# Low parts of W_in on VectorE, more of the convolution's additions on GpSimd

**Profiler page.** How to read it: one execution, slowest core, us unless ns; L and a number is a source line. 1 busy time by engine, 2 the same in 40 slices (tenths; PEclk the granted TensorE clock), 3 DMA queues, 4 the chain that set the end, 5 groups by cost and what they waited for, 6 DMA issues and landing times.

```text
span 1082.8 us, 13490 instructions
## 1 busy us (share of the span) xinstructions
PE 933.9 (86%) x4446; PEld 766.9 (71%) x4446; DVE 877.2 (81%) x974; ACT 622.4 (57%) x592; POOL 262.3 (24%) x284
## 2 busy tenths in 40 slices
PE   4999999791699983979999999999999999999710
PEld 3788888570468872768888888888888888888500
DVE  6279998979647875989898989898988989898248
ACT  7245353530232222747878787878787878887223
POOL 2158688350001101032212121212121111111000
PEclk8999999996889985889999999999999999999865
DMA  8211111131116242789999999999999999999466
GB/s 262 84 53 35 37 35 59 26 112 39 74 43 233 107 175 85 239 295 391 375 390 375 395 382 398 389 386 387 382 384 373 386 380 385 375 385 349 158 271 232
DMA packets 66299, 268.63 MB, mean 248 GB/s; under 512 B 15215, under 2 KB 28015, under 8 KB 40601
## 3 DMA queue, kind: packets, MB, share of 16 engines
q1 hardware_dynamic: 56761, 250.36, 61.9%
q0 software_dynamic: 9504, 17.85, 4.3%
HBM read 254.09 MB, written 30.86 MB: 263 GB/s over the span
## 4 chain that ended last, share of the span: by engine, by line
PE 81%; DVE 8%; issue 4%; ACT 3%; DMA 2%; SPq 0%; DVEq 0%; POOLq 0%; POOL 0%; ACTq 0%
PE ps L1021 11%; PE ps L1023 11%; PE ps L1022 11%; PE ps L899 8%; PE ps L1035 6%; PE ps L1036 6%; PE ps L1037 6%; PE ps L779 5%; PE ps L780 5%; PE ps L781 5%; PE ps L1010 3%; DVE arena L1496 2%; DVE ps L1155 2%; PE ps L1042 1%; PE ps L954 1%
## 5 line engine op out<-in xcount | busy, mean ns | idle before, releaser
L704 ACT ACTIVATE big<-arena 128x2048 fp32r<-128x2048 f32 x192 | 363.1, 1914 | 70.6 <-PE ps L1037 36.9
L1431 DVE TENSOR_TENSOR low<-arena,big 128x2048 fp32r<-128x2048 f32 x126 | 285.2, 2286 | 39.9 <-ACT big L704 37.2
L1021 PE MATMUL ps<-big,ring 128*128 128x512 f32 x512 | 205.5, 401 | 2.4 <-DVE ring L1436 2.4
L1023 PE MATMUL ps<-big,ring 128*128 128x512 f32 x512 | 201.2, 393 | 0.0
L1431 DVE TENSOR_TENSOR big<-arena,big 128x2048 fp32r<-128x2048 f32 x66 | 151.0, 2289 | 18.1 <-ACT big L704 14.7
L1155 DVE SCALAR_TENSOR_TENSOR ps<-arena,cols,ps 128x512 f32<-128x512 f32 (+1 forms) x174 | 137.2, 788 | 6.0
L1021 PEld LDWEIGHTS ps<-big,ring 128*128 128x128 f32 x512 | 97.0, 189 | 22.6 <-DVE ring L1436 2.8
L1023 PEld LDWEIGHTS ps<-big,ring 128*128 128x128 f32 x512 | 96.8, 189 | 22.5
L899 PE MATMUL ps<-big,ring 128*128 128x512 f32 (+1 forms) x432 | 104.7, 402 | 8.4 <-ACT arena L591 3.9
L1035 PE MATMUL ps<-big,hT 128*128 128x512 f32 x256 | 103.0, 402 | 8.9 <-DVE hT L1446 8.9
L779 PE MATMUL ps<-big,ring 128*128 128x512 f32 (+1 forms) x288 | 104.0, 361 | 0.4 <-DVE big L1119 0.4
(11 more groups left out here) (228 smaller groups left out, 1409.2 us busy)
## 6 DMA issues: line engine op xcount, KB each, us to landing
arena<-in_w_eg SPq DMA_DIRECT2D x64, 1024.0 KB, 7.6
arena<-in_w_eu SPq DMA_DIRECT2D x64, 1024.0 KB, 7.0
arena<-in_w_ed SPq DMA_DIRECT2D x64, 1024.0 KB, 7.2
arena<-in_x_prompt SPq DMA_DIRECT2D x16, 512.0 KB, 5.4
y_in<-y_scratch SPq DMA_DIRECT2D x8, 1024.0 KB, 12.7
arena<-in_w_in SPq DMA_DIRECT2D x12, 512.0 KB, 3.6
arena<-in_w_out SPq DMA_DIRECT2D x8, 512.0 KB, 4.0
x_scratch<-arena SPq DMA_DIRECT2D x8, 512.0 KB, 2.6
```

The lines of the kernel that those rows point to most:

```text
L704: act.activation(we_h[n % RING], raw[n % RING], ACT.Copy).then_inc(high_done, 1)
L1021: pe.matmul(out, part_h[b][:, k, :], wh[:, q, :], start=(k == 0), stop=False)
L1023: ins = pe.matmul(out, part_l[b][:, k, :], wh[:, q, :], start=False, stop=(k == KD - 1))
L1431: dve.tensor_tensor(we_l[n % RING], raw[n % RING], we_h[n % RING].bitcast(F32), ALU.subtract).then_inc(low_done, 1)
```

**Old kernel.**

- time, median of 3 (lowest to highest): 1084.33 us (1083.77 to 1084.92)
- the profiled execution: its own time, its span: 1084.51 us, 1082.8 us
- PE, DVE, ACT, POOL busy: 933.9, 877.2, 622.4, 262.3 us
- W_in: end of the last chunk's product: 204.77 us
- PE busy and granted clock, 240 to 260 us: 3.79 of 20 us, 0.73
- PE busy and granted clock, 260 to 280 us: 12.47 of 20 us, 0.68
- low part of a W_in chunk on POOL: 2.42 us
- low part of a W_out row block on DVE (same size): 1.16 us
- tap on DVE of 512, 606 columns: 0.79, 0.89 us

**Reference program.**

```python
z = rms_norm(x, norm1_g) @ w_in            # 1024 -> 512 (pooling) + 512 (value) + 512 (gate)
v = value * sigmoid(gate)                  # GLU
h = depthwise_conv(v, width=31) + bias     # 4 blocks of 128 channels
y_conv = swish(layer_norm(h))
y_pool = (trailing_mean(u) - u) @ pool_lin * pool_scale   # windows of 2, 4, 8 and 16 tokens
x = x + concat(y_pool, y_conv) @ w_out + b_out
x = x + hier_moe(rms_norm(x))
```

**Change tried.** VectorE, not GpSimd, makes the low parts of W_in's chunks from the third on: one ahead of the first GLU, then one after the first tap and one after the seventeenth of each channel block, the last among the taps behind part A. Channel block 1 is now added up by ScalarE and GpSimd in all its later 606 columns, and channel block 2 in the first 300 of them; VectorE keeps the other 306 of block 2 (part C, added up in PSUM) and all of block 3. So VectorE's taps in the output stage are those of block 3 alone. The table by chunk is filled anew, and waits follow the new semaphore.

```diff
-        CUT = BANK + 400
+        CUT = BANK + 300
         PART = {"A": (0, BANK), "B": (BANK, HW_), "C": (CUT, HW_)}
-        HELPED = [(0, BANK, HW_), (1, BANK, CUT)]
-        help_n = {2: (0, 6), 3: (0, 7), 4: (0, 7), 5: (0, 7), 6: (0, 3), 7: (1, 10), 8: (1, 10), 9: (1, 10)}
+        HELPED = [(0, BANK, HW_), (1, BANK, HW_), (2, BANK, CUT)]
+        help_n = {2: [(0, 9)], 3: [(0, 9)], 4: [(0, 9)], 5: [(0, 3), (1, 6)], 6: [(1, 9)], 7: [(1, 9)],
+                  8: [(1, 6), (2, 3)], 9: [(2, 14)], 10: [(2, 13)]}
...
             def load_w_in(j):
-                if j >= 3:
+                if j >= 5:
+                    sp.wait_ge(wl_later, j - 4)
+                elif j >= 3:
                     sp.wait_ge(wl_done, j - 2)
...
             for j in range(1, NCH):
-                pe.wait_ge(wl_done, j + 1)
+                if j >= 2:
+                    pe.wait_ge(wl_later, j - 1)
+                else:
+                    pe.wait_ge(wl_done, j + 1)
...
                 if t == 2:
                     pe.wait_ge(yp_dve, 3)
-                    pe.wait_ge(conv_done, 3)
-                    pe.wait_ge(help_done, 2 * TAPS)
+                    pe.wait_ge(conv_done, 2)
+                    pe.wait_ge(help_done, 3 * TAPS)
                     ln_mean(1)
                     ln_mean(2)
...
-            glu(0)
-            taps(TAPS, ("A", 0))
-            glu(1)
-            taps(TAPS, ("A", 1))
-            glu(2)
-            taps(TAPS, ("A", 2))
-            glu(3)
-            taps(TAPS, ("A", 3))
+            def w_low(j):
+                dve.wait_ge(wh_done, j + 1)
+                dve.tensor_tensor(part_l[j % 2], w_raw[j % 3].rearrange("p (k n) -> p k n", k=KD),
+                                  part_h[j % 2].bitcast(F32), ALU.subtract).then_inc(wl_later, 1)
+
+            w_low(2)
+            for c in range(NC):
+                glu(c)
+                taps(1, ("A", c))
+                w_low(2 * c + 3)
+                taps(16, ("A", c))
+                w_low(2 * c + 4)
+                taps(TAPS - 17, ("A", c))
...
-            taps(9, ("B", 2))
+            taps(6, ("C", 2))
+            w_low(11)
+            taps(4, ("C", 2))
             ln_center(0)
-            taps(5, ("B", 2))
+            taps(9, ("C", 2))
             difference(0)
-            taps(7, ("B", 2))
+            taps(12, ("C", 2))
             difference(1)
-            taps(8, ("B", 2))
+            taps(6, ("B", 3))
             difference(2)
-            taps(2, ("B", 2))
+            taps(2, ("B", 3))
             ln_normal(0)
...
-            taps(10, ("B", 3))
+            taps(4, ("B", 3))
...
                 if t == 0:
                     pooled_sample()
-                    taps(TAPS - 10, ("B", 3))
-                    dve.wait_ge(conv_step, steps[0])
-                    dve.engine_nop().then_inc(conv_done, 1)
-                    taps(10, ("C", 1))
-                if t == 1:
-                    taps(TAPS - 10, ("C", 1))
+                    taps(TAPS - 12, ("B", 3))
                     dve.wait_ge(conv_step, steps[0])
                     dve.engine_nop().then_inc(conv_done, 1)
...
             for step_j in range(1, NCH):
-                if step_j + 1 < NCH:
-                    w_low(step_j + 1)
                 if step_j in help_n:
-                    additions(*help_n[step_j])
+                    for h, n in help_n[step_j]:
+                        additions(h, n)
                 if step_j >= 10:
                     windows(POOL_ORDER[step_j - 10])
```

More of the change, by code:

```diff
@@ L278, in trunk_kernel @@
         prod_done, help_done, win_done, wl_dve = map(sem, ("prod_done", "help_done", "win_done", "wl_dve"))
-        fix_done, mixc_high, mixc_low = map(sem, ("fix_done", "mixc_high", "mixc_low"))
+        fix_done, mixc_high, mixc_low, wl_later = map(sem, ("fix_done", "mixc_high", "mixc_low", "wl_later"))
         zeros_set, yp_dve = sem("zeros_set"), sem("yp_dve")
@@ L388, in load_w_out @@
                 if k < 3:
-                    sp.wait_ge(wl_done, NCH + k - 2)
+                    sp.wait_ge(wl_later, NCH + k - 4)
                 elif k == 3:
@@ L415, in _ @@
             sp.wait_ge(xtr_done, NT)
-            sp.wait_ge(help_done, 2 * TAPS)
+            sp.wait_ge(help_done, 3 * TAPS)
             sp.wait_ge(var_done, 1)
@@ L432, in _ @@
                 if t == 4:
-                    sp.wait_ge(conv_done, 3)
-                    sp.wait_ge(help_done, 2 * TAPS)
+                    sp.wait_ge(conv_done, 2)
+                    sp.wait_ge(help_done, 3 * TAPS)
                     sp.wait_ge(st_tr, 2)
-                    sp.wait_ge(wl_done, NCH + len(POOL_WO))
+                    sp.wait_ge(wl_done, 2 + len(POOL_WO))
                     sp.wait_ge(wl_dve, len(DVE_WO))
@@ L557, in pool_in @@
                 act.activation(u_ext[:, g, PS + SEQ + PS:UW], dec, ACT.Copy).then_inc(u_done, 1)
-            made = [0, 0]
+            made = [0, 0, 0]
             def products(h, n):
@@ L566, in products @@
                     if h:
-                        act.wait_ge(help_done, TAPS)
+                        act.wait_ge(help_done, h * TAPS)
                 for j in range(made[h], made[h] + n):
@@ L596, in ln_square @@
                 if n == 0:
-                    act.wait_ge(help_done, 2 * TAPS)
+                    act.wait_ge(help_done, 3 * TAPS)
                 act.activation(sq[n][:, :, 0:w], hc[:, :, hc_at(tok):hc_at(tok) + w], ACT.Square).then_inc(sq_done, 1)
@@ L618, in _ @@
                 if step_j in help_n:
-                    h, n = help_n[step_j]
-                    products(h, n + (made[h] == 0))
+                    for h, n in help_n[step_j]:
+                        products(h, n + (made[h] == 0))
                 if j == 8:
@@ L928, in _ @@
             out_conv(1)
-            pe.wait_ge(wl_done, NCH + len(POOL_WO))
+            pe.wait_ge(wl_done, 2 + len(POOL_WO))
             pe.wait_ge(wl_dve, len(DVE_WO))
@@ L1150, in taps @@
                         j = at_tap.get((part, c), 0)
-                        run = hc[:, c, a:b] if part == "C" else acc_ps[:, 0:b - a]
+                        run = acc_ps[:, 0:b - a]
                         if j:
@@ L1596, in windows @@
                 pool.sem_inc(win_done, 1)
-            added = [0, 0]
+            added = [0, 0, 0]
             def additions(h, n):
```

**Predicted.** The prediction took GpSimd's additions and windows, then VectorE's normalization, to hold up TensorE's first output product, with VectorE's taps holding TensorE later. Gains of 10.5 against 8 gave about 2.3 us less, 1082.0 us; range 1076 to 1088.

**Effect.** Slower: a run takes 0.51% more time than it did.

The changed kernel takes 1089.93 us (median of four runs, 1088.33 to 1090.84) against 1084.2 us: the ratio is 1.0051, 95% interval 1.0036 to 1.0066. It is slower by 5.7 us; 1082.0 was forecast. The profiled execution took 1089.08 us, its span is 1087.3 us (1082.8 before).

A forecast was written before the change was run, and what follows sets the result against it.

The forecast's parts named there:

- GpSimd's ninety additions end near 187 us: GpSimd before the first windows: sixty additions at 1.535 us, thirty at 0.85, about 5 us besides, from 63.8 to 187 us.
- a line through two widths: Estimate of 0.85 us per 300-column GpSimd addition, taken from the profile rows for 606 and 400 columns.
- Handing over: On GpSimd's line of additions: about 5 us for two changes of channel block and waits on ScalarE.
- The windows then take 9.5 us, and VectorE stands 6 us before the first difference: GpSimd's first windows end near 197 us instead of 184.7; VectorE idles some 6 us before its first difference.
- From there to the end of the normalization: 24 us (197 to 221): On VectorE: short taps, the other differences and the normalization follow, ending near 221 us instead of 211.4.
- TensorE's first output product moves by as much, and 1.5 us return: TensorE's first output product moves by 9.5 us; about 1.5 us return because the first residual addition had waited for taps.
- Gains of 10.5 us: Time won in the output stage, from fewer VectorE taps, a closed TensorE gap and an earlier clock rise: 10.5 against 8.
- those listed (3.3, 4.44, and 1 to 1.5 us): Fewer taps before the third output product, 3.3; TensorE's wait before the means gone, 4.44; earlier clock rise, 1 to 1.5.
- The low parts fit into VectorE's waits for TensorE: VectorE during the W_in projection: its ten low parts fit into waits for TensorE, and its own taps finish early enough.
- The strongest way to slower: the additions run 5 us late, 1087 us: ScalarE's products held up delay GpSimd's additions 5 us, the normalization as much: 1087 us; slower by over 0.2% had chance 0.24.

**Why the prediction was wrong.**

Forecast were 1082.0 us, 2.3 us less than before; measured were 5.7 us more. The mechanism was forecast, a loss on GpSimd and VectorE against a gain behind it; the loss was put too low.

The main cause: the third set of additions (thirty of 300 columns) stands on GpSimd ahead of the first windows, the sliding sums of the pooling. These came 17.4 us later, VectorE stood idle for 10.1 us at the first difference that it makes of them, and the first normalization, behind it in VectorE's order, ended 18.0 us late. With those thirty additions cut to 8 columns, which leaves out that part of the convolution, the kernel took 1077.04 us; its ratio to the kernel before was 0.9928 instead of 1.0051. With the order on VectorE alone altered, so that twenty taps come ahead of the first difference and the normalization ahead of the second and third, it took 1083.59 us, a ratio of 0.9985.

The low parts moved alone, without the additions, took 1089.88 us, a ratio of 1.0039 (1.0024 to 1.0054), which is not told apart from the whole change. That is not the way in which the whole change got slow: alone they put the normalization off by 3.9 us, not 18.0, and that run has none of the gains of 11.4 us to set against it. Their part in the changed kernel is that seven of GpSimd's additions ran into them, which made that line some 4.7 us longer.

- *GpSimd's ninety additions end near 187 us.* This step failed, in the size of its terms: they ended at 192.7. Sixty long ones took 96.0 us, 1.60 each where 1.535 had been read off a trace in which VectorE made no low parts. Thirty short ones took 28.6, or 0.95 each where a line through two widths had given 0.85. Handing over cost 5.1 us, as assumed, so ScalarE's products were not the reason. With the low parts moved alone, thirty long additions took 49.0 us instead of 46.05 (the sum of their five groups in each timeline): an addition that ran into a low part on VectorE was slowed. In the changed kernel six of the sixty took 2.05 to 2.10 us, each beside a low part, and all others 1.25 to 1.52; these six account for the 3.9 us above the forecast of 92.1. Of the thirty short ones only one took longer (1.59 us, the others 0.71 to 0.86). So the line through two widths was itself too low, by about 2.3 of the 3.1 us that they ran over.
- *The windows then take 9.5 us, and VectorE stands 6 us before the first difference.* The 9.5 us were right; it stood 10.1 us, since the windows ended at 202.1 instead of 197.
- *From there to the end of the normalization: 24 us (197 to 221).* Measured: 27.2 us (202.2 to 229.4). The copy behind the first difference took 1.90 us (0.17 before) and the third difference 3.14 (1.30), each while GpSimd was busy. So the normalization moved by 18.0 us, not 9.5.
- *TensorE's first output product moves by as much, and 1.5 us return.* That it moves by as much was right (17.9 us for 18.0), and the 1.5 us did return: the second product began 19.3 us late, the first residual addition 17.8. But 1.4 us had been lost just before, a term that the forecast did not have: TensorE began its first product at half clock and took 7.22 us instead of 5.78.
- *Gains of 10.5 us.* Near in total, but not by its terms: those listed (3.3, 4.44, and 1 to 1.5 us) add up to 8.7 to 9.2, and 10.5 comes out only if the 1.5 us that return are counted a second time, having been taken off the loss already. Without that the forecast would have been about 1083.3 us. Measured: 4.8 us ahead of the third output product, 4.8 up to the means, and 1.8 in the means, which ran at a granted clock of 1.00 instead of 0.69 (3.45 us for 5.30): 11.4 us in all.
- *The low parts fit into VectorE's waits for TensorE.* In part: moved alone, they put the normalization off by 3.9 us and cost 0.39% (0.24% to 0.54%). Of the 3.9 us, 1.7 are a copy behind the third difference, which took 1.90 us (0.17 before) beside a sum of GpSimd.
- *The strongest way to slower: the additions run 5 us late, 1087 us.* The size came about (5.7 us, and 18.0 for the normalization), but not for the reason given, products of ScalarE held up: the reasons are those above. TensorE's stall of 3.9 us in the projection, not foreseen, was not the loss: with the first three short additions moved one chunk later it was gone, the normalization ended 1 us sooner, and the ratio to the kernel before was 1.0039 (1.0025 to 1.0053), not told apart from the change's 1.0051.

Up to the centering the account is 17.8 lost, 11.4 won, 6.4 late; at the first gather it is 6.1, and the spans differ by 4.5. Where the experts' stage takes in the rest was not looked into; single executions of the changed kernel differ by 2.5 us.

**What to carry to other kernels.**

When work goes to an engine that looks idle, ask what already stands behind it in that engine's order, and who waits for that: here the windows of 9.5 us, behind 125 us of additions, held up the normalization. Putting them ahead of the last additions was not tried. Take the durations of a balance between two engines from a trace in which both run what they will run, at the widths that they will have: 4% more on sixty additions and 12% more on thirty made 7 us, against a forecast gain of 2.3 us. An idle wait of TensorE can cost twice: the means took 5.30 us behind a gap of 4.4 us, and 3.45 us without it.

**What the runs showed of the hardware.**

VectorE's operations with two inputs in SBUF and GpSimd's additions hold each other up. Three lines of VectorE's timeline in the kernel after: a low part while GpSimd stood idle, one that started just behind an addition, and one that started just ahead of one:

```profile
49.69 1.23 DVE L1173 TENSOR_TENSOR ring<-arena,ring 128x1024 fp32r<-128x1024 f32 x1 [10.91 <-ACT ring L512]
...
75.72 2.41 DVE L1173 TENSOR_TENSOR ring<-arena,ring 128x1024 fp32r<-128x1024 f32 x1
...
180.55 1.22 DVE L1173 TENSOR_TENSOR ring<-arena,ring 128x1024 fp32r<-128x1024 f32 x1
```

And GpSimd's additions around the second and the third of them, from the chain:

```profile
75.55 1.51 POOL arena L1617
77.20 2.07 POOL arena L1617
79.40 1.51 POOL arena L1617
...
180.75 1.60 POOL arena L1617
```

The second low part took 2.41 us instead of 1.23, and the next addition 2.07 instead of 1.51. The third took 1.22 us, as if alone, and the short addition that started 0.2 us behind it took 1.60 where these take 0.83 on average. In the Trainium skill, the page "SBUF — State Buffer", section "Who interferes with whom", says that a VectorE instruction with two SBUF inputs contends with a GpSimd instruction that reads SBUF, since its second input comes through the shared read interface. The trace agrees by these numbers, and so does the run with the other order, where four low parts of W_out took 8.32 us beside GpSimd's sums and 4.62 us without them.

TensorE's clock: in the kernel before, the first product of 24 matmuls began behind 3.9 us of idleness, at a granted clock of 1.00 throughout this stretch, and took 5.78 us. In the changed kernel it began behind 8.7 us at half clock and took 7.22 us, and where the low parts alone were moved, behind 7.9 us, it took 8.48 us. The length of the wait does not explain this by itself: with the thirty additions cut to 8 columns the product began behind only 3.6 us and took 7.32 us. In the changed kernel the clock had also fallen before that wait, to a mean of 0.73 between 206 and 216 us, where TensorE was busy for 8.57 of 10 us. What tips it in each case is not shown here.
